# Moving the modulation rows of both gates from TensorE in the attention heads to VectorE in earlier stages

## What was changed

The eight `row` chunks become `late` chunks 8 to 15, and VectorE multiplies and sums all sixteen. Chunks 0 to 7 are read in u, where it was 0 to 3; 8 and 9 are read before the key tiles are squared, 10 to 13 after them (where it was 4 to 7), 14 and 15 in heads 4 and 6. There are now eight accumulators, some of them in the same place. The strips, their copy by ScalarE and their buffers go; the sum over the partitions stays. The transposing sums of shift and scale move ahead in TensorE's order, and the load of `xo_t` into head 5.

```diff
-CHUNKS += [("u", 1), ("late", 0), ("u", 2), ("u", 3), ("late", 1)]
-CHUNKS += [("late", 2), ("kv", 0), ("kv", 1), ("late", 3), ("kv", 2), ("kv", 3)]
-CHUNKS += [("late", j) for j in range(4, 8)] + [("q", j) for j in range(2)] + [("own", j) for j in range(3 * NB)]
+CHUNKS += [("u", 1), ("late", 0), ("late", 1), ("u", 2), ("late", 2), ("u", 3)]
+CHUNKS += [("late", 3), ("late", 4), ("late", 5), ("kv", 0), ("late", 6), ("late", 7), ("kv", 1), ("kv", 2)]
+CHUNKS += [("late", 8), ("kv", 3)] + [("late", j) for j in range(9, 14)]
+CHUNKS += [("q", j) for j in range(2)] + [("own", j) for j in range(3 * NB)]
 for _h in range(HEADS):
+    if _h in (4, 6):
+        CHUNKS += [("late", 12 + _h // 2)]
     CHUNKS += [("gate", 2 * _h), ("gate", 2 * _h + 1)]
-    if _h == 1:
-        CHUNKS += [("row", 0), ("row", 1)]
-    if _h >= 2:
-        CHUNKS += [("row", _h)]
...
-        macc = at("macc", 193, [P, DB])
+        macc = [at(f"macc{g}", kb, [P, DB]) for g, kb in enumerate((193, 193, 193, 195, 193, 112, 114, 156))]
...
# TensorE
+                if s == 5:
+                    late_columns(1)
...
-                    if part == 0 and sub == 1:
-                        late_columns(1)
+                    if part == 0 and sub < 2:
+                        late_columns(2 + sub)
...
-            late_columns(2)
             pe.wait_ge(s_kn, 1)
...
-            late_columns(3)
...
-            def gate_strips(m):
-
-                g, kh = divmod(m, 2)
-                place = arrived(pe, "row", m)
-                if m == 0:
-                    pe.wait_ge(s_zhy, 1)
-                    pe.wait_ge(s_csl, 1)
-                if kh == 0 and g:
-                    pe.wait_ge(s_rtaken, g)
-                strips(bank(7), place, kh).then_inc(s_used, 1)
-
-            def gate_row_sum(g):
-
-                pe.wait_ge(s_rcp, g + 1)
-                mmul(bank(7), ones, lrow2[g % 2][:, :], start=True, stop=True).then_inc(s_rsum, 1)
+            def gate_row_sum(g):
+
+                pe.wait_ge(s_lacc, 5 + g)
+                if g:
+                    pe.wait_ge(s_rtaken, g)
+                else:
+                    pe.wait_ge(s_zhy, 1)
+                mmul(bank(7), ones, macc[4 + g][:, :], start=True, stop=True).then_inc(s_rsum, 1)
...
-                if h == 1:
-                    gate_strips(0)
-                if h:
-                    gate_strips(h)
...
# ScalarE
                 if t == 0:
-                    act.wait_ge(s_lacc, 2)
+                    act.wait_ge(s_lsum, 4)
                     act.wait_ge(s_kfold, 1)
...
-                if h % 2:
-                    strips_out(h // 2)
...
# VectorE
-            def late(m, acc):
+            def late(m):
 
                 g, kh = divmod(m, 2)
+                acc = macc[g]
                 place = arrived(dve, "late", m)
-                if kh == 0 and g:
-                    dve.wait_ge(s_lsum, g)
+                if kh == 0 and g in (1, 2, 4):
+                    dve.wait_ge(s_lsum, (0, 1, 2, 0, 3)[g])
...
-                if s in (1, 2, 4, 7):
-                    late((1, 2, 4, 7).index(s), macc)
+                if s:
+                    late(s - 1)
+                if s == 7:
+                    late(7)
...
             signal(s_kfold)
+            dve.wait_ge(s_lsum, 4)
...
+            for m in range(8, 10):
+                late(m)
...
             ins.then_inc(s_kn, 1)
-            for m in range(4, 8):
-                late(m, macc)
...
+            for m in range(10, 14):
+                late(m)
...
                 cf_taps(4)
+                if h in (4, 6):
+                    late(12 + h // 2)
```

More of the change, by code:

```diff
@@ L86 @@
 SLOTS = 3
-JOINS = {("own", 2): 10, ("own", 3): 8, ("own", 8): 9, ("row", 0): 3, ("row", 1): 4, ("gate", 4): 12,
-         ("gate", 5): 13, ("gate", 10): 5, ("branch", 0): 11,
+JOINS = {("own", 2): 10, ("own", 3): 8, ("own", 8): 9, ("gate", 3): 3, ("gate", 4): 4, ("gate", 5): 12,
+         ("gate", 6): 13, ("gate", 10): 5, ("branch", 0): 11,
          ("branch", 6): 6, ("branch", 7): 7, ("wo", 0): 8, ("fi", 3): 9, ("fo", 0): 10}
-LEAVES = {("gate", 1): 8, ("gate", 2): 9, ("gate", 6): 10, ("gate", 8): 12, ("row", 4): 13, ("branch", 1): 11}
+LEAVES = {("gate", 1): 8, ("gate", 2): 9, ("gate", 6): 10, ("gate", 8): 12, ("gate", 10): 13, ("branch", 1): 11}
 Z_A, Z_CF, Z_NA, Z_HY = range(4)
@@ L250, in layer_program @@
         qsq = at("qsq", 22, [P, DB])
-        qT = at("qT", 156, [P, NB, P])
+        qT = at("qT", 197, [P, NB, P])
         ksq = at("ksq", 158, [P, DB])
@@ L269, in layer_program @@
         z_hi = {b: at(f"z_hi{b}", kb, [P, NB, P], F32R) for b, kb in ((Z_A, 62), (Z_CF, 66), (Z_NA, 36), (Z_HY, 64))}
-        lrow2 = [at(f"lrow2_{i}", kb, [P, DB]) for i, kb in enumerate((197, 158))]
         a_b = [at(f"a_b{i}", kb, [P, KEYS]) for i, kb in enumerate((14, 56))]
@@ L275, in layer_program @@
         a_pt = at("a_pt", 188.5, [P, KEYS])
-        lnt = at("lnt", 112, [P, 4, P])
-        lnq = at("lnq", 114, [P, NB, P])
+        lnt = at("lnt", 158, [P, 4, P])
+        lnq = at("lnq", 195, [P, NB, P])
         modr = at("modr", 169, [P, 4, DB])
@@ L334, in layer_program @@
         s_lsum = sem("s_lsum")
-        s_rcp = sem("s_rcp")
         s_rsum = sem("s_rsum")
@@ L339, in layer_program @@
         s_csg = sem("s_csg")
-        s_csl = sem("s_csl")
         s_cs = sem("s_cs")
@@ L509, in chunk_load @@
                     sp.wait_ge(s_qtr, 1)
-                elif CHUNKS[n] == ("row", 0):
+                elif CHUNKS[n] == ("gate", 3):
                     sp.wait_ge(s_prod, NBLK)
@@ L515, in chunk_load @@
                     sp.wait_ge(s_utr, NBLK)
-                elif CHUNKS[n] == ("gate", 4):
+                elif CHUNKS[n] == ("gate", 5):
                     sp.wait_ge(s_hy, 1)
@@ L736, in late_columns @@
                     o = 5 * HALF + 2 * (4 * g + i)
-                    mm = mmul(ps[:, o:o + 2], macc[:, i * P:(i + 1) * P], ones[:, 0:2], start=True, stop=True)
+                    mm = mmul(ps[:, o:o + 2], macc[g][:, i * P:(i + 1) * P], ones[:, 0:2], start=True, stop=True)
                 mm.then_inc(s_lsum, 1)
@@ L1121, in sin @@
                 func(f_h[:, :], f_a[:, :], ACT.Sin).then_inc(s_fsin, 1)
[L1123 to L1128, removed]
             def row_out(g):
@@ L1225, in _ @@
                 copy(kT[:, c, :], bank(KT_BANK[c], width=KEYS)).then_inc(s_kT, 1)
-            act.wait_ge(s_lsum, 4)
-            act.dma_start(xo_t[:, :], xown).then_inc(s_xown, 16)
             act.wait_ge(s_qms, 1)
@@ L1281, in _ @@
                     func(lnt[:, 1, :], lnt[:, 0, :], ACT.Abs_reciprocal_sqrt).then_inc(s_lr, 1)
+                    act.wait_ge(s_l2, 1)
+                    act.wait_ge(s_rsum, 1)
+                    act.dma_start(xo_t[:, :], xown).then_inc(s_xown, 16)
             def chunk_hi(kind, i):
@@ L1473, in token_scale @@
                    ALU.mult).then_inc(s_cy, 1)
-            nc.vector.memset(csp[:, :, 1:2], 0.0).then_inc(s_csl, 1)
             def own_tokens():
@@ L1574, in _ @@
             signal(s_kfold)
+            dve.wait_ge(s_lsum, 4)
+            own.mark(tt(sh2[:, :], ps[:, 5 * HALF:5 * HALF + 2 * KT:2], vcol("bmod", 3 * KT, KT), ALU.add))
+            tt(aff2[:, :], ps[:, 5 * HALF + 2 * KT:5 * HALF + 4 * KT:2], vcol("bmod", 4 * KT, KT),
+               ALU.add).then_inc(s_mod1, 1)
+            own.wait()
+            dve.wait_ge(s_mod1, 1)
+            own.done(stt(out=aff2[:, :], in0=aff2[:, :], scalar=1.0, in1=vcol("g2", 0, KT), op0=ALU.add,
+                         op1=ALU.mult))
+            for m in range(8, 10):
+                late(m)
             for t in range(KEYT):
@@ L1874, in _chunks @@
             c = _rows(w_mod[:, late[i // 2]:late[i // 2] + HALF], 4 * h, 4)
-        elif kind == "row":
-            c = _rows(w_mod[:, late[4 + i // 2]:late[4 + i // 2] + HALF], 4 * h, 4)
         elif kind == "u":
```

## The program it belongs to

```python
mx = (silu(c) @ w_mod + b_mod)[:, None, :]
sh1, sc1, g1, sh2, sc2, g2 = split(mx, 6, axis=-1)
hx = modulate(rmsnorm(x, g_norm1), sh1, sc1)
px = hx @ w_in                                  # hyena, keys, values, queries, branch gates
attn_x = na_latent(q, k, v, kc, vc, rpb)        # 8 heads
x_mix = run_mixer(px, attn_x, make_filt(1024))  # four branches, their gates, @ w_o
x = x + g1 * x_mix
x = x + g2 * swiglu(modulate(rmsnorm(x, g_norm2), sh2, sc2), w_ffn_in, w_ffn_out)
```

## Where the time went without the edit

| | |
|---|---|
| time, median of 3 runs | 583.67 us (581.12 to 610.26) |
| profiled execution: its time, span of the slowest core | 583.73 us, 581.9 us |
| spans of the 8 cores | 574.5 to 581.9 us |
| TensorE busy | 545.9 us (94%) |
| VectorE busy | 402.9 us (69%) |
| ScalarE busy | 216.8 us (37%) |
| chain that ended last: TensorE, VectorE, DMA | 86%, 7%, 3% of the span |
| DMA share in 330 to 370 us (heads) / 110 to 150 us (u) | 1.00 / 0.15 and 0.00 |

### One profiled run, no edit

The page is one execution under the profiler, slowest core; times in us unless marked ns, Lnnn a source line. Parts: engine busy times, 40 slices in busy tenths (PEclk is TensorE's granted clock), DMA queues, the critical chain, the costliest instruction groups (busy, mean ns, idle before and its releaser), DMA issues.

```text
span 581.9 us, 6486 instructions; the slowest of 8 cores (574.5 to 581.9 us)
## 1 busy us (share of the span) xinstructions
PE 545.9 (94%) x2484; PEld 391.2 (67%) x2484; DVE 402.9 (69%) x616; ACT 216.8 (37%) x256; POOL 100.9 (17%) x75
## 2 busy tenths in 40 slices
PE   2987999999999999979999999999999759999996
PEld 1323676768888888849888664455568647788885
DVE  3286868656659999133699888842239985988984
ACT  5564514200000020033110144434367475777762
POOL 0041033422333534000000100072080000000000
PEclk9999899999999999989999999999999887999999
DMA  8996452120411320568773599997779998999920
GB/s 225 332 324 234 128 208 73 72 73 0 171 57 64 144 73 0 216 217 264 273 274 139 191 310 338 339 344 279 263 240 310 344 349 301 322 333 338 356 90 37
DMA packets 21265, 125.80 MB, mean 216 GB/s; under 512 B 2161, under 2 KB 4337, under 8 KB 7410
## 3 DMA queue, kind: packets, MB, share of 16 engines
q1 hardware_dynamic: 19504, 120.62, 60.1%
q10 hardware_dynamic: 1730, 4.76, 2.9%
HBM read 124.85 MB, written 0.52 MB: 215 GB/s over the span
## 4 chain that ended last, share of the span: by engine, by line
PE 86%; DVE 7%; DMA 3%; ACT 2%; issue 1%; POOL 0%; SPq 0%; DVEq 0%; ACTq 0%; POOLq 0%
PE ps L741 16%; PE ps L742 15%; PE ps L743 15%; PE ps L832 11%; PE ps L881 8%; PE ps L613 3%; DVE raw_lo L1745 2%; PE ps L638 2%; PE ps L923 2%; PE ps L630 2%; PE ps L949 2%; PE ps L691 1%; DMA dl<-in_deltas 1%; PE ps L692 1%; PE ps L899 1%; PE ps L900 1%
## 5 line engine op out<-in xcount | busy, mean ns | idle before, releaser
L1745 DVE TENSOR_TENSOR raw_lo<-raw,raw_hi 128x2048 fp32r<-128x2048 f32 x41 | 93.6, 2290 | 9.2 <-ACT raw_hi L1105 8.2
L1105 ACT ACTIVATE raw_hi<-raw 128x2048 fp32r<-128x2048 f32 x41 | 78.6, 1917 | 19.6 <-PE ps L743 19.6
L832 PE MATMUL ps<-raw,ho 128*128 128x512 f32 x144 | 67.7, 614 | 2.5 <-DMA raw<-in_w 2.5
L741 PE MATMUL ps<-h_hi,whi 128*128 128x512 f32 x128 | 53.1, 415 | 4.1 <-DVE wlo L1431 4.1
L832 PEld LDWEIGHTS ps<-raw,ho 128*128 128x128 f32 x144 | 26.7, 194 | 39.5 <-issue 34.4
L743 PE MATMUL ps<-h_hi,wlo 128*128 128x512 f32 x128 | 50.9, 397 | 0.0
L742 PE MATMUL ps<-h_lo,whi 128*128 128x512 f32 x128 | 50.8, 397 | 0.0
L881 PEld LDWEIGHTS ps<-ho,raw 128*128 128x128 f32 x384 | 47.0, 190 | 3.8 <-issue 3.8
L881 PE MATMUL ps<-ho,raw 128*128 128x130 f32 (+1 forms) x384 | 47.5, 282 | 0.0
L741 PE MATMUL ps<-whi,h_hi 128*128 128x512 f32 x112 | 43.7, 390 | 0.0
L743 PE MATMUL ps<-whi,h_lo 128*128 128x512 f32 x112 | 43.6, 389 | 0.0
(11 more groups left out here) (250 smaller groups left out, 993.4 us busy)
## 6 DMA issues: line engine op xcount, KB each, us to landing
raw<-in_w SPq DMA_DIRECT2D x99, 1024.0 KB, 9.7
mod_w<-in_w SPq DMA_DIRECT2D x8, 1024.0 KB, 20.7
xr<-in_xc SPq DMA_DIRECT2D x8, 512.0 KB, 12.9
a_b<-in_bias ACTq DMA_DIRECT2D x8, 320.0 KB, 9.6
xr<-in_xc SPq DMA_DIRECT2D x1, 1024.0 KB, 11.3
modr<-in_gbias ACTq DMA_DIRECT2D x1, 1024.0 KB, 13.9
w_sb<-in_w SPq DMA_DIRECT2D x1, 768.0 KB, 11.6
ho<-in_xc SPq DMA_DIRECT2D x1, 632.0 KB, 13.6
```

The costliest lines, as they stand in the source:

```text
L741: mmul(o, a_hi, b_hi, start=start, stop=False)
L832: mm = mmul(o, x[:, k0 + k, :], place[:, k * width:(k + 1) * width], start=start and k == 0, stop=stop and k == n - 1)
L1105: return nc.scalar.activation(o, i, f, **kw)
L1745: tt(raw_lo[SLOT[WHERE[kind, i]]][:, :], place[:, :], hi_place(kind, i)[:, :].bitcast(F32), ALU.subtract).then_inc(s_lod, 1)
```

## Timing with the edit

The kernel now needs 2.2% more time.

| | before | after |
|---|---|---|
| median, beside each other in the first comparison | 582.39 us | 594.28 us (593.74 to 595.36) |
| ratio of undisturbed runs | 1 | 1.0225 (95%: 1.0193 to 1.0257) |
| the same in a second comparison, on another occasion | 1 | 1.0229 (95%: 1.0196 to 1.0261) |
| span of the slowest core in the profile | 581.9 us | 592.1 us |
| TensorE busy, VectorE busy | 545.9, 402.9 us | 542.1, 434.5 us |

The kernel became about 13 us slower. TensorE's strips are gone, VectorE's products are there, and the end came later all the same. Some runs of the kernel before, of over 600 us, were disturbed; the ratios leave them out, its medians don't.

A forecast was written before the change was run, and what follows sets the result against it. TensorE was taken to bound the kernel from u to the end of the heads. Savings of 7.8 and 5.1 us less a loss of 1.5 made 11.4 us off 583.7: 572 us predicted, range 566 to 580.

The forecast's parts named there:

- VectorE pays for chunks 14 and 15 in heads 4 and 6, where it is mostly idle: Heads 4 and 6: VectorE was to multiply the two chunks in mostly idle time; no separate cost was put on it.
- the heads' DMA gets lighter too: Heads: the DMA was to carry less once the strips go; no size was given.
- The size of the strips, 7.8 us: Heads: strips leave TensorE's chain, 1.85 us for the first two chunks and 1.00 for each of six others, 7.8 saved.
- The queries, 5.1 us to be saved: Queries: chunks 10 to 13 no longer wait for the shared accumulator, so 5.1 us of idle time and slow clock go.
- The 3 us of idle time and the slow clock: Second query chunk: TensorE idles about 3 us, then takes 5.4 us at a lowered clock instead of 3.6.
- a delay of 12 us fits into some 20 us of room: Key tiles: chunk 9's wait for its slot delays them about 12 us, within some 20 before TensorE wants them.
- The fold, 1.5 us lost: Fold's end, about 2 us before value tiles need the copied keys: one more late chunk of 3.1 us costs some 1.5.
- The strongest way to the other side: Late loads in the ring of three delay keys and queries, or u's chunks delay convolutions; eight 2 us waits bring 590.

## Looking back

### Why the prediction was wrong

The prediction was 572 us, from 7.8 us of strips saved in the heads, 5.1 us saved at the queries, and 1.5 us lost at the fold of the filter spectrum. Measured were 594.3 us, 2.25% above before. The main cause is not in that sum at all: the queue of weight loads, which issues in order, was blocked for 22.8 us and then for 26.6 us behind a slot whose chunk VectorE reads late. Dealing the slots out by the real order of reading, with nothing else altered, took the kernel from 593.8 to 586.0 us.

**The heads: "VectorE pays for chunks 14 and 15 in heads 4 and 6, where it is mostly idle", and "the heads' DMA gets lighter too".** This is the step that failed most. VectorE's time was there, but a chunk costs more than time: it holds a slot of the ring until it is read. Chunk 14 is loaded ahead of head 4's first gate chunk and read behind its second, at 389.9 to 397.7 us. The plan of the ring took the list's order for the order of reading, and gave its slot to chunk 15, in whose wait of 22.8 us all later loads shared. From 371 to 398 us the DMA share was 0.20 on the slowest core, against 0.97 before; TensorE then waited 8.2 us for a gate chunk (7.9 to 8.5 on four cores, 4.4 to 4.7 on the other four) and worked it off in 6.06 us, mostly at half its clock, instead of 3.6. So the heads, freed of 7.8 us, were as long as before on four cores (167.1 to 168.3 us) and 3.4 us longer on the four others. The second block, 26.6 us until chunk 15 was read, brought the third branch chunk to GpSimd at 433.0 us, 12 later than before on the slowest cores; its splitting ran into the branches, which took 28.1 to 29.3 us instead of 25. With nothing changed but the slot numbers, the kernel took 586.0 us beside 593.8: 7.8 of the 13 us. Branches were then 25.1 and the stretch of own tokens and heads 160.6 us on five of eight cores, and no core waited for a gate chunk. With chunks 14 and 15 left out altogether, on a chip with a lower clock, it stood at 0.9996 of the kernel before, where the new slot numbers alone gave 1.0035; that VectorE pays for the two chunks out of idle time is therefore not wholly true either. With the new slot numbers its products of chunk 15, 3.1 us alone, took 10.3 to 14.2 us beside GpSimd's splitting on three cores, and TensorE waited 3.5 to 7.5 us for the softmax behind them; without the two chunks that wait is on no core.

**The size of the strips, 7.8 us.** Nearly right: 167.9 to 160.6 is 7.3. It was earned only where loads and GpSimd let it be.

**The queries, 5.1 us to be saved.** Wrong in sign and in reach. The 3 us of idle time and the slow clock were read off the profile page, which shows the slowest core, and even there they come to less than 5.1: TensorE waited 2.5 us and lost 1.8 to the clock, 4.3 in all. On core 6 of the same execution the load of the second query chunk took 4.7 us instead of 6.7 and TensorE waited 0.4 us for it, and seven of the eight cores needed 12.3 to 13.7 us from the keys to the own tokens, against 16.1 on the core of the page: on most cores there was nothing to save. And the step that a delay of 12 us fits into some 20 us of room counted the room for the key tiles only, which were in time, and not for the four chunks behind them. Chunk 9's load waited for its slot until 214.2 us and landed at 220.4, so that the keys were ready at 243.7 instead of 225.9, nearly 18 us later where 12 were reckoned. The four chunks behind the keys were before read from 225.9 to 252.9, the 11.9 us of wait included, and now from 243.7 to 255.8 without it: the wait went, as predicted, but the first query chunk, loaded at 234.9 before, could now be loaded only at 249.7, and TensorE waited 3.8 us for it. With chunks 8 and 9 left out this stretch took 10.8 us on all eight cores, against 12.1 to 16.9 with them.

**The fold, 1.5 us lost.** Roughly right, somewhat too much: TensorE's wait for the copied keys was 0.3 us, and u and the key-value stages together grew by 2.6 us in the median of the cores, 1.6 of it two column sums that moved ahead, of which the stretch behind got back one, 0.8. So about 1 us was lost outside the column sums.

**The strongest way to the other side** was named as loads in the ring of three that come too late, at 590 us (eight waits of 2 us on top of 572 are 588). That is what happened at the queries, the smaller part of the loss. The ring of the heads, with more slots, was passed over.

**What stays open.** The kernel with the new slot numbers is still 0.9% slower than before. Two causes are seen in it: the queries (13 to 16 us, where 10.8 is possible), and VectorE's products of chunk 15 stretched to 14.2 us beside GpSimd on the slowest core, for which TensorE waited 7.5 us. They lie on different cores: the slowest core had its queries in 13.0 us and lost its time in the heads (171.0 us), and the four cores with late queries had their heads in 160.6 us and ended after 576 to 578 us, against 582.8 of the slowest. How much each would give back alone isn't shown; on the chip with the lower clock, new slot numbers without chunks 8 and 9 gave 0.9955 of the kernel before, against 1.0035 with them. Why four cores of eight have the late queries, and other cores in another execution, is open: in both executions of the changed kernel they are the cores that enter u later (55.3 us or more, against 55.0 or less), and their loads take longer (the first query chunk 7.2 us on core 2, 4.9 on core 1). That neighbours loading at once take from each other is only a guess.

### What to carry to other kernels

When a product moves from one engine to another, its buffer moves too: ask who frees it and when, and which loads are queued behind that, before counting the engine's idle time. Where a ring is planned from the order of a list, the plan must know the order of reading across all engines; a chunk read late should not stand in a slot that an urgent load waits for. And a gain read off the slowest core's page should be looked up on a second core before it goes into a sum.

### What the runs showed of the hardware

VectorE's products of two SBUF tensors (raw chunk and accumulator) came to a near standstill beside GpSimd's splitting: four of them took 14.21 us, from 407.5 to 421.7, while GpSimd's four instructions ran from 407.1 to 421.1 and were only a little longer than alone (4.8 us against 4.5, 2.3 against 1.9). It isn't a matter of halved speed: the four products took 2.1, 4.9, 2.3 and 4.9 us, and each ended 0.5 us after one of GpSimd's instructions, as if each had waited for a whole one. The Trainium skill, page "SBUF — State Buffer", section "Who interferes with whom", states that a VectorE instruction with two SBUF inputs contends with a GpSimd instruction that reads SBUF, that what they contend for is locked by one of them, and that the order of issue decides which one is blocked. By that rule, the trace agrees: each of the four products began 0.3 to 0.6 us after an instruction of GpSimd, and they took 14.2 us against 3.1. A product of one SBUF tensor, the first of chunk 14, was held up too: 4.37 us against 0.48. For estimates: the chain of short dependent products paid once per product, where the one long split in the branches paid once (5.46 us against 2.28).

TensorE worked at a lower clock after waits of 2.5 us (a query chunk before the change: 5.4 us instead of 3.6), 3.8 us (the two query chunks: 8.83 instead of 7.0), 4.4 to 4.7 us (a gate chunk: 5.4 to 6.7 instead of 3.6) and 7.9 to 8.5 us (a gate chunk: 5.9 to 6.3 instead of 3.6; granted clock 0.50 from 404 to 412 us, that is 1.2 GHz). It did not after 0.4 us on core 6 before the change, nor after 1.3 us on core 5 after the change (3.7 us for a query chunk). So each of the longer waits cost 1.8 to 3.1 us beyond its own length, and the longest ones not more than those of 4.5 us.

One chip granted 0.93 to 0.96 of the clock in the profiled executions, with stretches at 0.81 (core 5 with the new slot numbers: 0.81 from 548 to 565 us) where the others showed only 1.00 and 0.50, and the unchanged kernel took 597.8 us on it against 579.7 to 583.7 elsewhere. The ratio of the changed kernel, in two comparisons away from that chip, was the same within 0.0004.
